# The ring of PSUM banks passes once over the pair that holds the sample's scores

**Profile.** One profiled execution on the slowest core, in us unless ns is written; L12 is line 12 of the kernel. 1 busy time (PEld: TensorE's weight loads), 2 busy tenths in 40 slices (PEclk: granted clock), 3 DMA queues, 4 the chain that ended last, 5 costly groups with the idle time before them and its releaser, 6 DMA issues.

```text
span 3441.5 us, 74436 instructions; the slowest of 8 cores (3399.0 to 3441.5 us)
## 1 busy us (share of the span) xinstructions
PE 2934.0 (85%) x24824; PEld 1693.7 (49%) x24824; DVE 1968.0 (57%) x3482; ACT 1363.5 (40%) x2042; POOL 510.6 (15%) x460
## 2 busy tenths in 40 slices
PE   1788788878778788888888888877999999999997
PEld 1455555555455555454555555443444444444444
DVE  0556666556757566557667666442455455455444
ACT  1444444545245454443455444331332332332221
POOL 2011111111112211111111011030210310210300
PEclk8999999999889899999999999999999999999998
DMA  9579776777988976677545354439253253253253
GB/s 174 109 146 172 149 160 126 143 131 152 185 165 135 155 113 110 103 141 141 82 88 105 64 114 84 87 115 221 73 173 135 92 184 124 81 192 111 97 183 117
DMA packets 166090, 450.18 MB, mean 131 GB/s; under 512 B 25667, under 2 KB 78147, under 8 KB 148427
## 3 DMA queue, kind: packets, MB, share of 16 engines
q0 software_dynamic: 75264, 195.45, 36.0%
q1 hardware_dynamic: 90463, 249.97, 23.7%
HBM read 577.82 MB, written 74.51 MB: 190 GB/s over the span
## 4 chain that ended last, share of the span: by engine, by line
PE 60%; DVE 12%; issue 11%; DMA 10%; ACT 5%; DVEq 1%; SPq 0%; ACTq 0%; POOL 0%; POOLq 0%
PE ps_pair L484 29%; PE ps_pair L851 9%; DMA sb_Xb<-pool,sb_ptT 5%; PE ps_pair L703 5%; PE ps_pair L739 3%; PE ps_pair L617 2%; PE ps_pair L593 2%; PE ps_one L764 2%; DVE sb_smx L1520 2%; PE ps_one L633 1%; PE ps_pair L743 1%; DVE sb_TG L1505 1%; PE ps_one L753 1%; DMA sb_w_fs<-w_d 1%; DVE sb_aT L1236 1%
## 5 line engine op out<-in xcount | busy, mean ns | idle before, releaser
L484 PE MATMUL ps_pair<-sb_h2Tb,sb_w_fs 128*128 128x512 bf16 (+1 forms) x3040 | 630.7, 369 | 30.4 <-DMA sb_w_fs<-w_d 18.1
L1809 POOL DMA_INDIRECT sb_Xb<-pool,sb_ptT x256 | 242.8, 948 | 1772.3 <-PE ps_pair L593 494.7
L484 PEld LDWEIGHTS ps_pair<-sb_h2Tb,sb_w_fs 128*128 128x128 bf16 x3040 | 288.7, 98 | 369.7 <-issue 47.6
L1421 DVE TENSOR_REDUCE sb_mx<-ps_pair 128x1 f32<-128x512 f32 (+2 forms) x576 | 331.3, 616 | 77.0 <-PE ps_pair L593 49.9
L703 PE MATMUL ps_pair<-sb_ident,sb_Xb 128*128 128x128 bf16 x4096 | 290.9, 227 | 96.4 <-DMA sb_Xb<-pool,sb_ptT 50.1
L1116 ACT COPY sb_XT<-ps_pair 128x1024 bf16<-128x1024 bf16 x256 | 259.1, 1013 | 235.0 <-PE ps_pair L703 210.2
L1105 ACT ACTIVATE sb_Ps<-ps_pair,sb_sm_n 128x1024 bf16<-128x1024 f32 (+1 forms) x136 | 145.4, 1069 | 490.0 <-DVE sb_sm_n L1522 293.5
L1236 DVE TENSOR_TENSOR sb_aT<-sb_SIL,ps_pair 128x512 bf16<-128x512 f32 (+1 forms) x198 | 126.8, 643 | 359.0 <-ACT sb_SIL L1203 355.7
L1077 ACT ACTIVATE sb_PTb<-ps_pair 128x1024 bf16<-128x1024 f32 x320 | 286.7, 898 | 94.5 <-PE ps_pair L617 48.2
L851 PE MATMUL ps_pair<-sb_w_f,sb_aT 128*128 128x512 bf16 x1452 | 318.4, 379 | 3.6 <-DVE sb_aT L1236 3.6
L703 PEld LDWEIGHTS ps_pair<-sb_ident,sb_Xb 128*128 128x128 bf16 x4096 | 255.1, 102 | 130.3 <-issue 117.0
(11 more groups left out here) (215 smaller groups left out, 4220.7 us busy)
## 6 DMA issues: line engine op xcount, KB each, us to landing
sb_w_fs<-w_d SPq DMA_DIRECT2D x95, 1024.0 KB, 5.7
sb_xr<-xpT SPq DMA_DIRECT2D x64, 256.0 KB
sb_R<-xp SPq DMA_DIRECT2D x32, 512.0 KB, 4.8
yp<-sb_R SPq DMA_DIRECT2D x32, 512.0 KB, 4.3
w_d<-w_ff POOLq DMA_DIRECT2D x22, 512.0 KB
hT_d<-sb_hT SPq DMA_DIRECT2D x8, 1024.0 KB
sb_wq<-w_ada POOLq DMA_DIRECT2D x32, 256.0 KB
sb_hT<-hT_d SPq DMA_DIRECT2D x8, 1024.0 KB
```

The lines of the kernel that those rows point to most:

```text
L484: m = h.matmul(o, lhs(kc), rhs(kc), start=kc == 0, stop=kc == KC - 1)
L1421: out(h.tensor_reduce(out=x[:, t, d:d + 1], in_=src[:, 0:w], axis=AX.X, op=ALU.max), "mx", j, t, d)
L1809: h.indirect_dma_start(out=Xb[m % NXB][:, :], out_offset=None, in_=pool_d[g][:, :], in_offset=bass.IndirectOffsetOnAxis(ap=ptT[0:NPG, 2 * ...
```

**Timings so far.**

| what | value |
| --- | --- |
| time, median of 3 runs | 3433.9 us (3431.27 to 3438.28) |
| the profiled execution's own time | 3443.01 us |
| its span on the slowest core (core 2) | 3441.5 us |
| TensorE busy | 2934.0 us (85%) |
| VectorE busy | 1968.0 us (57%) |
| ScalarE busy | 1363.5 us (40%) |
| TensorE's share of the chain that ended last | 60% |
| granted TensorE clock, core 2 | 0.96 of full |

**Computes.**

```python
def step(carry, pid):
    m, l, acc = carry
    c = cache_kv_latent[layer, pid]
    kr = cache_k_rope[layer, pid]
    s = scores(c, kr)
    m_new = jnp.maximum(m, jnp.max(s, -1))
    corr = jnp.exp(m - m_new)
    p = jnp.exp(s - m_new[..., None])
    acc = acc * corr[..., None] + jnp.einsum('bhtk,bkl->bhtl', p, c.astype(f32))
    return (m_new, l * corr + jnp.sum(p, -1), acc), None
```

**Modification.** After the sample's scores have been given a pair, its number is kept. The next time the ring would hand out that pair, it goes on to the following one instead and forgets the number. So each pair of scores is passed over once, and the order in which banks are given out afterwards shifts by a pair. The matmuls, their order and the work of the other engines stay the same.

```diff
--- before.py
+++ after.py
@@ -444,11 +444,19 @@
 
 
     def pe_program(h):
+        s_bank = [None]
+
+        def pass_scores():
+            if ring_at[0] % 6 == s_bank[0]:
+                ring_at[0] += 2
+                s_bank[0] = None
+
         def open1(*k):
             if k[0] in SMALL:
                 b = small[small_at[0] % len(small)]
                 small_at[0] += 1
             else:
+                pass_scores()
                 b = ring_at[0] % 6
                 ring_at[0] += 1
             if last_out[b]:
@@ -461,8 +469,11 @@
 
         def open2(*k):
             ring_at[0] += ring_at[0] % 2
+            pass_scores()
             b = ring_at[0] % 6
             ring_at[0] += 2
+            if k[0] == "s":
+                s_bank[0] = b
             for c in (b, b + 1):
                 if last_out[c]:
                     h.wait_ge(*last_out[c])
```

**Predicted.** TensorE was taken to set the pace, so its PSUM waits are nearly all lost time. Longer waits, +55 us, and late openers, some 15, less about a third taken up by other waits, gave +48 us: 3482 us, range 3445 to 3525.

**Effect.** Run time went up by 4.1%.

The change makes the kernel slower: the ratio to the kernel before is 1.0413 with a 95% interval of 1.0361 to 1.0465, that is about 0.0413 x 3438 = 142 us. In four of its six runs, the profiled one among them, cores 4 to 7 ran at a lower clock than the others, so the median of all six, 3665.01 us, is no measure of the change, and the ratios and times given here leave such runs out; the other two took 3571.57 and 3593.26 us. There the span went from 3441.5 to 3552.2 us, +110.7 us; on cores 0, 1 and 3 it grew by 130.8, 145.7 and 124.8 us.

The account below looks back on a forecast made before the run.

Parts of the forecast that it names:

- What bounds the kernel: From the projections to the end of the prompt's attention, TensorE sets the pace, busy 912.49 of 1060.00 us.
- The mechanism: Openers swap the wait for the scores' pair (81.7 us) for a later one, in attention for the prompt's score block.
- The length of a wait: Score block's pair freed 0.57 us later at a narrow block, about 1.2 us for most; summed with about 1.1 us.
- The forecast's sum for the direct waits: Some 50 of 61 waits lengthened by about 1.1 us, +55 us; late openers +15; a third absorbed; +48 us.
- late openers: Openers of PSUM pairs that came just too late to wait before and now wait as well, some 15 us.
- a third taken up elsewhere: About a third of the added waiting is taken up by TensorE's other waits, for pages and small banks.
- 61 waits: TensorE's waits for the scores' pair before the change, projections and attention: 81.7 us in all, 1.34 us each.
- the rival explanation: Passing over a pair at all costs time, as two pairs are left to rotate, whatever frees them; no chance given.
- The forecast's way to the other side: VectorE-freed row maxima or projections' tiles are mostly the neighbours: over half of 81.7 us goes, about 3390 us; faster 0.14.

**Why the prediction had the direction and missed the size.**

The forecast was 3482 us in a range of 3445 to 3525, slower with a chance of 0.78. The kernel became slower by 4.13%, about 142 us, where +48 us were forecast, and it lies above the range.

What bounds the kernel: right. TensorE sets the pace in the attention. It was busy 1109.56 of 1307.54 us there, and the waits it gained lengthened the stage by 51.9 of its 88.9 us.

The mechanism, that the wait for the scores' pair is exchanged for a later one for the prompt's score block, since ScalarE frees both and takes the scores first: right for the attention, and it is the main cause of the measured outcome: the attention makes 2.52% of the 4.13%. Waits of TensorE for the scores' exponential went from 88.4 us to none, those for the block's exponential from 7.7 to 141.7 us on core 2. At one place read in both traces, the matmuls of the prompt's gate started 3.04 us behind the reduction of the scores before and 4.16 us after. The proof is an interaction: passing over the pair in the attention alone made the kernel 2.5% slower (ratio 1.0252), but with ScalarE's two exponentials in the other order the very same pass made it 1.35% faster (0.9914 against 1.0049), and faster than the kernel before. So in the attention it isn't the passing that costs, but what the engine that frees the neighbour does first.

The length of a wait, about 1.1 us more each: right at the place read, with 1.12 us, but too high as a mean. At the three openers that the forecast counted (transposed pages, gates, score blocks), the attention's waits went from 69.9 us in 46 to 133.8 us in 62, that is from 1.52 to 2.16 us each, 0.64 us more, in 16 more waits.

The forecast's sum for the direct waits, +55 us for those already there, +15 us for late openers, a third taken up elsewhere, hence +48 us: near in size, and partly by luck. 15 of its 61 waits stood in the projections, where no score block follows. In the attention all waits for the two exponentials together grew by 61.4 us, where the sum has 70, and TensorE's idle time by 51.9 us, so that about a sixth and not a third was taken up elsewhere. Over the whole span of core 2 idle time grew by 58.7 us.

The first step that failed, and the larger part of the miss: the sum ended with the waits and held no term for TensorE's clock. The attention's matmuls, the same in number and kind, were busy 37.0 us longer and the whole kernel's 52.0 us longer, nearly as much as the idle time added (58.7 us). Of the 110.7 us that core 2 lost, the forecast's 48 leave 63 us, and 52.0 of them are this missing term. The granted clock of core 2 fell from 0.960 to 0.946, which is 109 us more at 1.2 GHz. The trace of before showed what was needed for such a term: the clock was 0.97 from 1150 to 2210 us, where TensorE was busy 86% of the time, and 0.91 in this stretch, where it was busy 78%:

```profile
830.00:1150.00 320.00, 249.69 (x2798) 166.66 (x2795) 212.68 (x412) 142.90 (x202) 62.53 (x81) 0.91 0.85 151
```

That the added waits brought the clock down is argued from this and from six kernels with the same matmuls, in which idle time and time at 1.2 GHz rise together (from 474.7 to 566.2 us, and from 231 to 384 us); no run changed the one without the other. The Trainium skill, TensorE: Matmul & The Clock Gate, in its section "A second HAM failure mode: psum-queue depth-cycling", describes a kernel whose cycling through PSUM banks leaves short idle times between groups of matmuls, so that its clock goes to and fro between the two levels and throughput falls. The traces here agree: with the added short waits for PSUM pairs came 109 us more at the lower level, in 82 stretches where there were 46.

The second step that failed: the projections had no term of their own. The forecast's 61 waits were counted over both stages, and all were priced as if a score block stood behind the scores. Passing over the pair in the projections alone cost 1.37% (ratio 1.0137), about 47 us. There the neighbours are the projections' own tiles, which VectorE frees, and the forecast held these to be the way in which the change could win. But VectorE frees them only after a ScalarE instruction on the same tile. In one place of the trace that instruction stood behind the scores' exponential, and TensorE waited 3.47 us; in another ScalarE was free and TensorE still waited 1.06 us, which fits the rival explanation as well, that the pass leaves too few pairs to rotate. How much each of the two makes stays open, as no run separated them here. Waits for them grew, among others from 29.8 to 39.7, from 10.9 to 24.9 and from nothing to 23.4 us.

Together: 2.52% from the attention and 1.37% from the projections are 3.9% of the 4.1% measured.

The forecast's way to the other side, that the neighbours are mostly freed early and the kernel gains: it didn't come about, as TensorE waited for the neighbours in both stages. With the block's exponential put ahead of the scores' in the attention, so that the neighbour was freed early, the kernel did gain (0.9914).

**What to carry to other kernels.**

A ring of buffers that passes over a slow one sends its next user to the neighbour, so ask what frees the neighbour and whether that stands behind the slow one's own release in the same engine's program; if it does, the pass makes the wait longer. Look first for the order on the releasing engine: here ScalarE stood idle for 1.5 us beside a finished block, and only with its order changed did the same pass pay. And where TensorE sets the pace, count an added wait more than once: here each microsecond of added idle time came with 52.0 / 58.7 = 0.9 us of added busy time on core 2, and with 0.6 to 1.1 us on the three cores beside it, as the clock went down with it.

**What the runs showed of the hardware.**

The clock's share of the loss was not expected. What it looks like close up, at the matmuls of one of the prompt's gates in the attention, in the busy time by stretch, with the clock in the third column from the right. First the kernel before, the stretch ahead of these matmuls and the one behind their start:

```profile
1546.00:1553.10 7.10, 4.51 (x58) 2.87 (x56) 4.82 (x9) 1.56 (x5) 2.52 (x3) 0.99 0.35 83
1553.10:1557.20 4.10, 4.10 (x12) 1.56 (x13) 0.00 (x0) 1.39 (x3) 0.36 (x1) 0.60 1.02 218
```

and the same of the kernel after:

```profile
1613.65:1620.75 7.10, 3.38 (x54) 2.39 (x51) 4.83 (x9) 2.32 (x4) 2.87 (x3) 1.00 0.49 121
1620.75:1624.85 4.10, 4.10 (x12) 1.55 (x13) 0.00 (x0) 0.60 (x1) 0.00 (x0) 0.58 1.05 209
```

TensorE was idle 2.59 and 3.72 us at the end of the first stretch, in which the clock was still full but for a hundredth, and the matmuls that follow ran in large part at 1.2 GHz, 11 of them in 4.12 us and 10 in 3.88 us. With only 1.09 us of idle time in front of them, in the kernel with both the pass and ScalarE's other order, the same group of 11 took 2.53 us. So a pause can be paid a second time in the matmuls behind it. It isn't always: another gate of the kernel before stood behind a pause of 2.56 us, and the matmuls behind it ran at the full clock:

```profile
1332.11:1336.21 4.10, 4.10 (x38) 2.41 (x39) 0.94 (x2) 2.50 (x5) 0.53 (x1) 1.00 0.93 146
```

What decides between the two isn't shown here. At the first place the lower clock was there before the change, too; what the change added over the whole kernel is more such falls, 82 stretches at 1.2 GHz on core 2 where there were 46.
